# A decoder layer on one core: the samples' tile fifth instead of first, stores in another order, overflow order computed later

## The diff under test

The samples' tile takes position 4 of the delta block. Its states are loaded in the step before they are used, into the part of `qkvT` that the first four tiles no longer need. The `xt`, `h`, `hT` and `xg` buffers no longer hold them. Waits that counted positions are rewritten with `whole_to` and `states_before`. In the projection block ScalarE issues `blocks_out()` before the last `pool_out`, and SyncE issues three stores earlier. `overflow_order` moves from the end of the delta block into the expert block, behind the first gate, with buffers of its own.

```diff
                     turns(e, NCONV // 2, load_columns)
+                    sp.dma_start(old_o, spool_d[0, :, DSEQ:, :]).then_inc(state_out, 16)
+                    sp.dma_start(tab_d, empty_d).then_inc(state_out, 16)
...
+                    for par in range(2):
+                        e.wait_ge(tail_ready[par], (NCONV + G) // 2)
+                    sp.dma_start(tails_o, tailT[:, :, :].rearrange("p c t -> p (c t)")).then_inc(state_out, 16)
                     e.wait_ge(proj_done[0], (NCONV + G) // 2 + 1)
                     sp.dma_start(wblk[0], gate_columns(2)).then_inc(z_in[0], 16)
                     e.wait_ge(yb_ready, 3 * G)
                     sp.dma_start(yb_d.rearrange("g p t -> p g t"), ybT[:, :, :]).then_inc(state_out, 16)
-                    for par in range(2):
-                        e.wait_ge(tail_ready[par], (NCONV + G) // 2)
-
-                    sp.dma_start(tails_o, tailT[:, :, :].rearrange("p c t -> p (c t)")).then_inc(state_out, 16)
-                    sp.dma_start(old_o, spool_d[0, :, DSEQ:, :]).then_inc(state_out, 16)
-                    sp.dma_start(tab_d, empty_d).then_inc(state_out, 16)
...
+                    blocks_out()
                     pool_out(G - 1)
-                    blocks_out()
                     silu_z(0)
                     silu_z(1)
...
-            st_s = [h[:, :].rearrange("p (s e) -> p s e", e=P), hT[:, :, :]] + [
-                x[:, :].rearrange("p (s e) -> p s e", e=P) for x in xg]
-            vseq = xt[0:NS, :].rearrange("p (s e) -> p s e", e=P)
+            st_s = [rows_of[:, k * D:(k + 1) * D].rearrange("p (s e) -> p s e", e=P) for k in range(H)]
+            vseq = rows_of[0:NS, H * D:(H + 1) * D].rearrange("p (s e) -> p s e", e=P)
...
-            ORDER = [PT] + list(range(PT))
-            SAMPLE, LAST = 0, NT - 1
+            SAMPLE, LAST = 4, NT - 1
+            ORDER = list(range(SAMPLE)) + [PT] + list(range(SAMPLE, PT))
...
-                    for hh in range(H):
-                        sp.dma_start(st_s[hh], sdelta_d[0, :, hh].rearrange("s d e -> d s e")).then_inc(sst_in, 16)
                     sp.dma_start(xct.rearrange("p n i -> p (n i)"), xct_d).then_inc(xc_in, 16)
...
+                    sp.dma_start(xt[:, :], x_d[0, at(0), :]).then_inc(xt_in, 16)
...
-                        if i == 4:
-                            dead(3)
+                        if i == SAMPLE:
+                            dead(SAMPLE - 1)
+                            for hh in range(H):
+                                sp.dma_start(st_s[hh], sdelta_d[0, :, hh].rearrange("s d e -> d s e")).then_inc(sst_in, 16)
+                        if a == SAMPLE + 1:
+                            for hh in range(H):
+                                e.wait_ge(state_out[hh], 16)
                             load_own_gu(0)
...
-                        if a == SAMPLE:
-                            e.wait_ge(ks_raw, 1)
-                            for hh in range(H):
-                                pool.tensor_tensor(st_s[hh], st_s[hh], bc(eglast_s[:, :, hh], P), ALU.mult
-                                                   ).then_inc(scaled, 1)
...
                                 egr.unsqueeze(1).broadcast_to((P, 2, H, P)), ALU.mult).then_inc(kq_ready, 1)
+                        if a == SAMPLE:
+                            e.wait_ge(ks_raw, 1)
+                            for hh in range(H):
+                                pool.tensor_tensor(st_s[hh], st_s[hh], bc(eglast_s[:, :, hh], P), ALU.mult
+                                                   ).then_inc(scaled, 1)
...
                     place(LAST)
-                    overflow_order(e)
...
                         gate(e, q, q % 2, lst[:, q, 2:3])
+                        if q == 0:
+                            overflow_order(e)
                         if q >= 1:
```

More of the change, by code:

```diff
@@ L1007, in build @@
                                                                              "ex_ready"))
-            both_ready, fixed, slot_ready, ochain = S("both_ready"), S("fixed"), S("slot_ready"), S("ochain")
-            cleared2, xg_cleared, h_last = S("cleared2"), S("xg_cleared"), S("h_last")
+            both_ready, fixed, slot_ready = S("both_ready"), S("fixed"), S("slot_ready")
+            xg_cleared, h_last = S("xg_cleared"), S("h_last")
             counted, h_half = S("counted"), S("h_half")
             z_done, z_read = S("z_done"), S("z_read")
-            ORDER = [PT] + list(range(PT))
-            SAMPLE, LAST = 0, NT - 1
+            SAMPLE, LAST = 4, NT - 1
+            ORDER = list(range(SAMPLE)) + [PT] + list(range(SAMPLE, PT))
             def steps(step):
@@ L1020, in steps, with whole_to, states_before @@
                     step(tile(t + 1), tile(t), tile(t - 1), tile(t - 2))
+            def whole_to(n):
+                return n + 1 if n < SAMPLE else n
+            def states_before(n):
+                return 1 + n if n <= SAMPLE else n
             def at(n):
@@ L1064, in step @@
                             load_yb(i)
-                        if i == 4:
-                            dead(3)
+                        if i == SAMPLE:
[5 more added lines that the diff above has]
+                                e.wait_ge(state_out[hh], 16)
                             load_own_gu(0)
-                        if i == 7:
-                            dead(6)
+                        if i == LAST:
+                            dead(LAST - 1)
                             load_own_gu(1)
-                            e.wait_ge(ya_ready, 5)
+                            e.wait_ge(ya_ready, SAMPLE)
                             load_shared_dn(0)
@@ L1083, in step @@
                         if a == LAST:
-                            e.wait_ge(st_ready, NT)
+                            e.wait_ge(st_ready, states_before(NT))
                             sp.dma_start(dp_o[0, 0].rearrange("h d e -> d h e"), st).then_inc(delta_out, 16)
@@ L1093, in step @@
                             e.wait_ge(norm_ready, r + 1)
-                            sp.dma_start(xt[:, :], x_d[0, at(r + 1), :]).then_inc(xt_in, 16)
+                            if r + 1 == SAMPLE:
+                                sp.dma_start(xt[0:NS, :], xs_d.rearrange("s t d -> (s t) d")).then_inc(xt_in, 16)
+                            else:
+                                sp.dma_start(xt[:, :], x_d[0, at(r + 1), :]).then_inc(xt_in, 16)
                             e.wait_ge(h_ready, r + 1)
@@ L1097, in _ @@
                     steps(step)
-                    for hh in range(H):
-                        e.wait_ge(state_out[hh], 16)
                     e.wait_ge(h_out, 16 * LAST)
@@ L1112, in step @@
                         tri = C("tri_s") if p == SAMPLE else C("tri")
-                        if p == SAMPLE:
-                            pool.memset(on, 0.0).then_inc(cleared2, 1)
-                            pool.memset(xt[:, :], 0.0).then_inc(cleared2, 1)
+                        if p == 0:
                             pool.memset(st, 0.0).then_inc(st_ready, 1)
+                            for k in range(2):
+                                pool.memset(xg[k][:, :], 0.0).then_inc(xg_cleared, 1)
                         if p == 2:
@@ L1233, in step @@
                             e.wait_ge(kq_ready, a + 1)
+                            if a == 0:
+                                e.wait_ge(z_read, 2)
                             if a == SAMPLE:
-                                e.wait_ge(z_read, 2)
                                 sample_state_rows()
                             else:
-                                e.wait_ge(st_ready, a)
+                                e.wait_ge(st_ready, states_before(a))
                                 wait(e, ya_ready, a)
@@ L1271, in step @@
                             e.wait_ge(a_ready, i + 1)
-                            e.wait_ge(x_ready, i)
+                            e.wait_ge(x_ready, whole_to(i))
                             per_head(b[0], lambda hh: aT[:, hh, :], lambda hh: X[:, hh, :]).then_inc(y32_done, 1)
-                        if p == SAMPLE:
+                        if p == 0:
                             turn(b[4], lambda hh: qkvT[:, ORDER[p], H + hh, :]).then_inc(turned, 1)
@@ L1290, in step @@
                         if whole_tile:
-                            e.wait_ge(y32_ready, i)
-                            e.wait_ge(xt_ready, i)
+                            e.wait_ge(y32_ready, whole_to(i))
+                            e.wait_ge(xt_ready, whole_to(i))
                             e.wait_ge(qk_ready, i + 1)
@@ L1311, in step @@
                                 e.wait_ge(kd_ready, 1)
-                            if p != SAMPLE:
+                            if p != 0:
                                 turn(b[4], lambda hh: qkvT[:, ORDER[p], H + hh, :]).then_inc(turned, 1)
                             if whole_tile:
-                                e.wait_ge(xt64_ready, i)
```

(73 more changed lines are left out.)

2 lines of the change are left out of this document (removed).

## The program it belongs to

```python
def decoder_layer(x, delta0, conv0, pool0, start, ...):
    proj = x @ w_in                                  # 1024 -> 2568 columns
    ya, conv_new, delta_new = gdn_mixer(proj, conv0, delta0, ...)   # causal conv, SiLU, gated delta rule, 4 heads of 128
    yb, pool_new = pool_mixer(proj[..., COL_P:COL_P + D_B], pool0, start, pool_w, pool_scale)
    mix = jnp.concatenate([ya, yb], axis=-1) @ w_out
    h = layer_norm(ALPHA * x + mix, ln1_g, ln1_b)
    y = layer_norm(ALPHA * h + hier_moe(h, ...), ln2_g, ln2_b)      # top-1 group of 4, top-2 of its 8 experts
    return y, delta_new, conv_new, pool_new

def step(S, xs):                                     # the delta rule, chunk by chunk, per head
    q_i, k_i, u_i, w_i, qk_i, g_i = xs
    v_new = u_i - w_i @ S
    o = (q_i * exp(g_i)) @ S + qk_i @ v_new
    S = S * exp(g_last) + (k_i * exp(g_last - g_i)).T @ v_new
    return S, o
```

## The kernel as it stood

| | before |
|---|---|
| median of three runs | 1067.04 us |
| profiled execution, its own time | 1060.76 us |
| its span | 1058.0 us |
| mean granted TensorE clock | 0.948 of full speed |
| busy TensorE matmul | 937.6 us (89%) |
| busy VectorE | 424.8 us (40%) |
| busy ScalarE | 181.1 us (17%) |
| busy GpSimd | 220.6 us (21%) |

### Its profile

The page is one execution under the profiler, slowest core; times in us unless marked ns, Lnnn a source line. Parts: engine busy times, 40 slices in busy tenths (PEclk is TensorE's granted clock), DMA queues, the critical chain, the costliest instruction groups (busy, mean ns, idle before and its releaser), DMA issues. The chain is left out here.

```text
span 1058.0 us, 13203 instructions
## 1 busy us (share of the span) xinstructions
PE 937.6 (89%) x5256; PEld 528.0 (50%) x5256; DVE 424.8 (40%) x972; ACT 181.1 (17%) x381; POOL 220.6 (21%) x224
## 2 busy tenths in 40 slices
PE   6999999999959989999999997249899999989682
PEld 4666666655536836666677654223333333333131
DVE  0433432558513145667767664711111111111086
ACT  1223132211114011112211101011111111111112
POOL 1010110141003310233421322211021112110157
PEclk9999999999989689999999999569999999999987
DMA  6110110130265503122113132469969999989693
GB/s 269 39 40 23 39 40 20 40 81 20 65 192 161 199 11 110 50 82 108 60 61 131 51 120 60 168 214 398 377 237 383 410 425 423 398 368 406 275 329 139
DMA packets 61947, 185.76 MB, mean 176 GB/s; under 512 B 22788, under 2 KB 36168, under 8 KB 52584
## 3 DMA queue, kind: packets, MB, share of 16 engines
q1 hardware_dynamic: 34320, 154.61, 38.1%
q0 software_dynamic: 7952, 19.09, 4.8%
q10 hardware_dynamic: 19616, 11.24, 3.7%
HBM read 163.48 MB, written 29.50 MB: 182 GB/s over the span
## 5 line engine op out<-in xcount | busy, mean ns | idle before, releaser
L391 PE MATMUL pj<-space 128*128 128x384 f32 (+1 forms) x864 | 268.4, 472 | 11.8 <-DMA space<-in_xt_dram 8.3
L391 PEld LDWEIGHTS pj<-space 128*128 128x128 f32 x864 | 164.2, 191 | 110.6 <-issue 14.8
L1926 PE MATMUL e<-space,xgT 128*32 128x512 f32 x1040 | 166.2, 602 | 4.1 <-issue 3.0
L1926 PE MATMUL e<-space,acT 128*32 128x512 f32 x552 | 83.1, 592 | 0.7 <-ACT acT L2004 0.7
L1926 PE MATMUL e<-szT,acT 128*32 128x512 f32 x184 | 82.7, 592 | 0.0
L1926 PEld LDWEIGHTS e<-space,xgT 128*32 128x32 f32 x1040 | 44.1, 111 | 66.5 <-issue 66.5
L2050 DVE SCALAR_TENSOR_TENSOR ac<-sg,lst,e 128x256 f32<-128x256 f32 x23 | 11.1, 481 | 164.2 <-ACT sg L2000 164.2
L1172 PE MATMUL b<-space 128*128 128x512 f32 x144 | 66.8, 607 | 0.5 <-DVE xt L1575 0.5
L1172 PE MATMUL b<-space,yaT 128*128 128x512 f32 x144 | 66.2, 604 | 0.0
L1926 PE MATMUL e<-qkvT,xgT 128*32 128x512 f32 x432 | 65.7, 610 | 0.0
L1861 POOL DMA_INDIRECT picked_dram<-yo,lst x23 | 22.7, 988 | 206.3 <-PE e L1910 161.7
(11 more groups left out here) (340 smaller groups left out, 1210.4 us busy)
## 6 DMA issues: line engine op xcount, KB each, us to landing
space<-in_w_gate_up_dram SPq DMA_DIRECT2D x22, 2048.0 KB, 18.3
space<-in_w_down_dram SPq DMA_DIRECT2D x23, 1024.0 KB, 11.9
qkvT<-in_w_gate_up_dram SPq DMA_DIRECT2D x10, 2048.0 KB, 11.1
space<-in_wcol_dram SPq DMA_DIRECT2D x20, 512.0 KB, 3.5
szT<-in_w_down_dram SPq DMA_DIRECT2D x8, 1024.0 KB, 16.4
space<-picked_dram SPq DMA_DIRECT2D x8, 1024.0 KB, 5.9
qkvT<-h_dram SPq DMA_DIRECT2D x9, 512.0 KB, 12.3
space<-in_w_out_dram SPq DMA_DIRECT2D x1, 4096.0 KB, 17.0
```

The costliest lines, as they stand in the source:

```text
L391: last = pe.matmul(pj[par][:, bank * 512:bank * 512 + m], wblk[par][:, k, :], xT[:, k, a:a + m], start=(k == 0), stop=(k == KT - 1))
L1926: last = pe.matmul(out[at, :], lhsT[:, at], theirs if j == GROUP - 1 else mine, start=start, stop=stop)
```

## Expected

Three places bound differently: ScalarE's block stores (projection), TensorE (delta block), VectorE's overflow order (end). Terms -3, -1.5, +2.5 and -5.8 gave about -8 us: 1059 us, 1048 to 1069 in 8 of 10 cases.

## Timing with the edit

Slower: a run takes 2.1% more time than it did.

The kernel after the change takes 1086.58 us (median of 4 runs, 1085.21 to 1088.2), the kernel before 1067.01 us beside it. The ratio is 1.0208, 95% interval 1.0171 to 1.0245: slower by about 2% (1.7 to 2.5%).

The account below looks back on a forecast made before the run.

Parts of the forecast that it names:

- the price of the samples' step in the middle: Delta block, samples' tile fifth: state products 7 us at full clock, state updates 3.5 us, waits for VectorE 5 us.
- exposed inversion: Delta block, whole tile first: its block inversion has nothing to hide behind, about 8 us.
- the first output step: Delta block, the first tile's attention and output projection: shorter by about 18 us.
- waiting for the weights: Delta block, whole tile first: TensorE stands through about 13 us of the w_out load.
- The samples' missing inversion: Delta block, fifth place: the inversion that the samples' tile does not need gives back 3.5 us.
- The projection block: End of that block: earlier block stores gain 3 us of 7.5 us, a shorter pause 1.5 us more.
- hold up the last pooled output: End of projection block: block stores issued first delay the output that TensorE's last product needs, by an estimated 5 us.
- The end of the routing: Overflow order computed after the first expert gate: first gather starts at about 689 us, 5.8 us gained.
- The second gate: Expert block: its delay is covered by the down product, so the moved overflow order costs TensorE nothing.
- The strongest way to slower: Samples' step: TensorE waits through four state updates, 12 us extra; projection block gains nothing; 1075 us; slower overall 0.18.

## Afterwards

### Why the prediction was wrong

The forecast was a gain of 8 us, to 1059 us; the kernel became about 2% slower, 1086.58 us.

**Main cause.** It is the samples' tile in fifth place. With the tile first again and the rest of the change kept the kernel took 1048.39 us, 0.9855 (0.9813 to 0.9896) of the kernel before, so the place costs 1.036 and the rest gains 1.45%. Between these two kernels the spans differ by 37.1 us, and most of it is known:

- 12.4 us: the first prompt tile's inversion now stands between the two gate products with nothing beside it (14.7 us between them in place of 2.4 us). In another execution with the tile fifth and without the half clock there it was 12.1 us, so 2.6 us of this are clock.
- 12.2 us: TensorE waits for the 4 MB of output weights. First in order, the samples' reading product (64 narrow matmuls, which multiply the sample states by keys and queries) had covered that load. With the weights in three loads, the 1 MB needed first ahead, the wait fell to 2.1 us and the kernel to 1.0097 of before.
- 9.1 us: GpSimd scales the states at the end of its work in the step, so VectorE waits for it and is then held up beside it. With the scaling early the step fell from 75.9 to 65.0 us, 1.7 us of it in the reading product ahead of the scaling. The timed gain of that run, 0.5%, is not clear of noise.
- The rest, 3.4 us, is the balance of smaller differences of both signs, among them some 6 us more for the updates, 2.8 us of lower clock behind the wait for the weights, and 2.5 us less in the steps before.

**The step of the sum that failed** is the price of the samples' step in the middle: 7 us for the reading product, 3.5 us for the updates and 5 us of waits, 15.5 us over a prompt tile's step. It measured 44.4 us (75.85 against 31.5 us). The reading product took 10.0 us, as its narrow matmuls did not hold the full clock, and the product behind it 1.8 us more. The updates and waits, priced at 8.5 us, are 32.7 us: with the updates left out the step took 43.2 us. The trace of before could have shown much of this. From its timeline (L1208 is the update product), and TensorE's row from 384 to 391 us, in which 0.52 is the granted clock:

```profile
375.75 1.98 PE L1208 MATMUL b<-xt,space 64*128 64x512 f32 x4
...
384.01 3.77 PE L1208 MATMUL b<-xt,space 64*128 64x512 f32 x4 [4.30 <-DVE xt L1500]
387.72 3.46 PE L1172 MATMUL b<-space 128*128 128x512 f32 x4
384.00:391.00 7.00, 6.99 (x8) 2.33 (x8) 2.41 (x3) 0.00 (x0) 0.00 (x0) 0.52 0.00 0
```

The four update products alone take 1.98 us each at full clock, 7.9 us. Behind the wait of 4.3 us TensorE was busy, but at half clock. And the update is a chain: split on VectorE, product on TensorE, addition on VectorE, four times, with one buffer for the split values. With the tile first, leaving it out saves 16.1 us.

**The sums.** For the delta block the forecast added 8 us of exposed inversion, 18 us less for the first output step (with the wait for the weights in it), 7, 3.5 and 5 us for the samples' step and 3.5 us given back: that makes 2 us, and it counted 2.5. For the projection block it took 5 us off 7.5 us and counted 3. Neither slip changes the forecast.

**What was right.** The first output step was to become shorter by 18 us, with 13 us of waiting for the weights in it: 18.9 us and 12.2 us. The samples' missing inversion was to give back 3.5 us: the three steps before the samples' became 2.5 us shorter. The exposed inversion was priced at 8 us, too low: it measured 12.4 us, or 9.8 us without the half clock.

**The projection block** was to gain 4.5 us. The delta block starts 7.6 us earlier. I had feared that the block stores, issued first, hold up the last pooled output by 5 us. They were issued by 287.15 us, and the output began at 287.20 us, 0.3 us behind the end of its product at 286.88 us, where it had been 0.04 us: they cost 0.3 us. Which of the stores' moves gains how much no run separates; with the tile first the block starts as early, at 305.04 us.

**The end of the routing** was to gain 5.8 us and cost nothing later. From the last count to the first turn it gained 4.3 us (19.66 to 15.32 us). From there to the end the kernel takes 3.0 us more. That lies in the overflow pass (the expert pass beyond the fixed ones): 16.7 us before, 19.8 us after. TensorE waits 2.25 us for the gather of its rows, and then 16 matmuls take 8.77 us instead of 7.13 us. The pass's list is ready 23.6 us behind the first turn, so its weights are asked for 26.7 us behind that turn and not 23.6 us. With the tile first and the list late the same wait is 2.37 us, the 16 matmuls take 10.15 us, and the stretch is 3.9 us longer than before, so the tile's place is not the cause. That the late weights hold up the gather and the matmuls is argued, no run tried it. The second gate itself, behind which the list is now computed, was covered as forecast: TensorE runs through it without a wait.

**The strongest way to slower** was named rightly, waits of TensorE for VectorE and GpSimd through the updates, but with 12 us more than counted, and with no gain in the projection block. The samples' step was 29 us more, and the block's gain came.

### What to carry to other kernels

Before work is moved because it stands in a bad place, write down what it covers there: here the samples' step hid a 4 MB load and another tile's block inversion, and both came to light once it was gone. Price a chain between engines by leaving it out or by its end-to-end time at the clock that it ran at, not by the waits in the list; busy time at half clock is missing there. When a step joins a fuller pipeline, go through each engine's order of work anew: an instruction that was early for an idle engine is late behind the others' work.

### What the runs showed of the hardware that was not expected

**VectorE beside GpSimd.** The split of 64x1024 values, two inputs in SBUF, takes 1.21 us alone and 5.38 us beside GpSimd's scaling: it started at 525.38 us and ended at 530.76 us, 1.1 us behind the scaling's end at 529.68 us. It took 5.38 us again in the two other kernels that update in fifth place with the scaling late, and 1.21 us with the scaling early. The addition ahead of it, with one of its inputs in PSUM, took 1.28 us beside the scaling and 1.28 us without it. The Trainium skill, page SBUF — State Buffer, section Who interferes with whom, says that a VectorE instruction with two SBUF inputs contends with a GpSimd instruction that reads SBUF, for a port pair that is locked exclusively. The trace agrees with that, but the split here was held up over more than one of the four scalings (each about 1.9 us).

**The clock without a pause.** Through the 64 narrow matmuls of the reading product TensorE was shown busy without a break, 10.0 of 10.0 us in the window from 486 to 496 us, at a mean clock of 0.74, and the next product ran at half: 3.76 us. The same product takes 3.76 us behind the narrow matmuls in every kernel here that has them, with the tile first or fifth; the 64 themselves took 8.3 to 11.4 us with the tile fifth, so the clock falls at differing points of them. With four wide products in their place it ran at full clock, 1.95 us. So here the clock fell without a pause in the busy time.

**The clock after a wait.** After 12.15 us of waiting, eight matmuls took 6.53 us; after 0.52 us, 3.70 us. The Trainium skill, page TensorE: Matmul & The Clock Gate, section HAM oscillation — how this bites in real kernels, describes that waits for transfers return the engine to the lower clock and the work behind pays for it; these two runs agree. The wait alone does not settle it where it is short: after the same waits of 2.07 and 0.78 us for VectorE, the same 16 matmuls took 3.78 us in one execution and 2.05 us in another.
